# The expert pass written once, with the differences between classes skipped inside each unit

## What was changed

TensorE, ScalarE and VectorE no longer branch to a copy of the pass. The pass of 42 units is written once for the loop and once for the last expert, and what depends on the class is put under conditions inside each unit; a second value, `whole`, tells whether the expert has no folded tile. A unit's wait for its low part is as before one wait ahead of its products, but these are now ordered by kind: all high by high, then low by high, then high by low. With two tiles, several steps of ScalarE and VectorE treat the second before the first.

```diff
-        def tiles_of(cls):
-            return range(1 if cls < 2 else 2)
-
-        def folded(cls):
-
-            return {0: 0, 2: 1}.get(cls)
-
-        def by_class(eng, cls, body):
-
-            with eng.If(cls > 0):
-                with eng.If(cls > 1):
-                    with eng.If(cls > 2):
-                        body(3)
-                    with eng.Else():
-                        body(2)
-                with eng.Else():
-                    body(1)
-            with eng.Else():
-                body(0)
-
         def class_of(eng, e):
             return eng.value_load(cls_i[0:1, bass.ds(e, 1)], min_val=0, max_val=3)
+
+        def whole_of(eng, e):
+            return eng.value_load(cls_i[0:1, bass.ds(e + N_EXP, 1)], min_val=0, max_val=1)
...
-            def step(j, u, cls, last):
+            def step(j, u, cls, whole, last):

                 c, q = u // 4, u % 4
-                up_to = folded(cls)
-                if u < 4 * EC and q == 1:
+                def gate_ready():
                     act.wait_ge(pe_half, gm(j, u + 1))
                     if c:
                         act.wait_ge(S["e_tr"], 2 * EC * j + 2 * c)
-                    for t in tiles_of(cls):
-                        if t == up_to:
-                            act.copy(e_raw[:], ps[:, t, :]).then_inc(S["e_silu"], 1)
-                        else:
-                            ins = act.activation(e_a[:, t, :], ps[:, t, :], ACT.Silu)
-                    if up_to is None:
-                        ins.then_inc(S["e_silu"], 2)
+
+                if u < 4 * EC and q == 1:
+                    with act.If(cls > 0):
+                        with act.If(cls > 1):
+                            gate_ready()
+                            act.activation(e_a[:, 0, :], ps[:, 0, :], ACT.Silu)
+                            with act.If(cls > 2):
+                                act.activation(e_a[:, 1, :], ps[:, 1, :], ACT.Silu).then_inc(S["e_silu"], 2)
+                            with act.Else():
+                                act.copy(e_raw[:], ps[:, 1, :]).then_inc(S["e_silu"], 1)
+                        with act.Else():
+                            gate_ready()
+                            act.activation(e_a[:, 0, :], ps[:, 0, :], ACT.Silu).then_inc(S["e_silu"], 2)
+                    with act.Else():
+                        gate_ready()
+                        act.copy(e_raw[:], ps[:, 0, :]).then_inc(S["e_silu"], 1)
...
                 if u == JOB - 1:
+                    with act.If(cls > 1):
+                        act.wait_ge(pe_half, gm(j, JOB))
+                        for h in range(2):
+                            act.copy(y_hi[1][:, h * C:(h + 1) * C], ps[:, Y_BANK[1][h], :])
                     act.wait_ge(pe_half, gm(j, JOB))
-                    for t in tiles_of(cls):
-                        for h in range(2):
-                            act.copy(y_hi[t][:, h * C:(h + 1) * C],
-                                     ps[:, Y_BANK[t][h], :]).then_inc(S["y_hi_s"], 1 if cls > 1 else 2)
+                    for h in range(2):
+                        act.copy(y_hi[0][:, h * C:(h + 1) * C], ps[:, Y_BANK[0][h], :]).then_inc(S["y_hi_s"], 1)
...
-                if u < 4 * EC and q == 2 and up_to is not None:
-                    act.wait_ge(S["e_tr"], 2 * EC * j + (2 * c + 1))
-                    act.activation(e_a[:, up_to, :], ps[:, 6, :], ACT.Silu).then_inc(S["e_silu"], 1)
+                if u < 4 * EC and q == 2:
+                    with act.If(whole < 1):
+                        with act.If(cls > 1):
+                            act.wait_ge(S["e_tr"], 2 * EC * j + (2 * c + 1))
+                            act.activation(e_a[:, 1, :], ps[:, 6, :], ACT.Silu).then_inc(S["e_silu"], 1)
+                        with act.Else():
+                            act.wait_ge(S["e_tr"], 2 * EC * j + (2 * c + 1))
+                            act.activation(e_a[:, 0, :], ps[:, 6, :], ACT.Silu).then_inc(S["e_silu"], 1)
...
             def expert(j, last):
-                cls = class_of(act, j)
-
-                def body(cls):
-                    for u in range(JOB):
-                        step(j, u, cls, last)
-
-                by_class(act, cls, body)
+                cls, whole = class_of(act, j), whole_of(act, j)
+                for u in range(JOB):
+                    step(j, u, cls, whole, last)
...
                 if u < 4 * EC and q == 3:
+                    with dve.If(cls > 1):
+                        dve.wait_ge(pe_half, gm(j, u + 1))
+                        dve.wait_ge(S["e_silu"], 2 * EC * j + (2 * c + 2))
+                        dve.tensor_tensor(e_a[:, 1, :], ps[:, 3, :], e_a[:, 1, :], ALU.mult)
                     dve.wait_ge(pe_half, gm(j, u + 1))
                     dve.wait_ge(S["e_silu"], 2 * EC * j + (2 * c + 2))
-                    for t in tiles_of(cls):
-                        ins = dve.tensor_tensor(e_a[:, t, :], ps[:, 2 + t, :], e_a[:, t, :], ALU.mult)
-                    ins.then_inc(S["e_ufree"], 1)
+                    dve.tensor_tensor(e_a[:, 0, :], ps[:, 2, :], e_a[:, 0, :], ALU.mult).then_inc(S["e_ufree"], 1)
...
                 if u % 4 == 1 and 4 < u <= 4 * EC + 1:
-                    dve.wait_ge(S["e_hi"], EC * j + c)
                     b0 = 0 if c == EC else 4
                     blk = slice(4 * c - 4, 4 * c)
-                    for t in tiles_of(cls):
-                        turned = ps[:, b0 + t, :].rearrange("p (k s) -> p k s", k=4)
-                        if t == folded(cls):
-                            own = ea_hi[:, blk, t * P + H:(t + 1) * P]
-                            ins = dve.tensor_tensor(own, turned[:, :, H:P], own.bitcast(F32), ALU.subtract)
-                        else:
-                            tt = slice(t * P, (t + 1) * P)
-                            ins = dve.tensor_tensor(ea_lo[:, blk, tt], turned, ea_hi[:, blk, tt].bitcast(F32), ALU.subtract)
-                    ins.then_inc(S["e_lo"], 1)
+                    turned = [ps[:, b0 + t, :].rearrange("p (k s) -> p k s", k=4) for t in range(2)]
+
+                    def high_ready():
+                        dve.wait_ge(S["e_hi"], EC * j + c)
+
+                    def all_low(t):
+                        tt = slice(t * P, (t + 1) * P)
+                        return dve.tensor_tensor(ea_lo[:, blk, tt], turned[t], ea_hi[:, blk, tt].bitcast(F32), ALU.subtract)
+
+                    def own_low(t):
+                        own = ea_hi[:, blk, t * P + H:(t + 1) * P]
+                        return dve.tensor_tensor(own, turned[t][:, :, H:P], own.bitcast(F32), ALU.subtract)
+
+                    with dve.If(cls > 0):
+                        with dve.If(cls > 1):
+                            with dve.If(cls > 2):
+                                high_ready()
+                                all_low(1)
+                            with dve.Else():
+                                high_ready()
+                                own_low(1)
+                        high_ready()
+                        all_low(0).then_inc(S["e_lo"], 1)
+                    with dve.Else():
+                        high_ready()
+                        own_low(0).then_inc(S["e_lo"], 1)
...
-            def products(dst, a_hi, a_lo, b_hi, b_lo, start, stop, own_low):
-
-                pe.matmul(dst, a_hi, b_hi, start=start, stop=False)
-                if not own_low:
-                    pe.matmul(dst, a_lo, b_hi, start=False, stop=False)
-                return pe.matmul(dst, a_hi, b_lo, start=False, stop=stop)
+            def products(g, cls, cells):
+
+
+                pe.wait_ge(lo_done, g + 1)
+                for dst, a_hi, _, b_hi, _, first, _ in cells(0):
+                    pe.matmul(dst, a_hi, b_hi, start=first, stop=False)
+                with pe.If(cls > 0):
+                    for dst, _, a_lo, b_hi, _, _, _ in cells(0):
+                        pe.matmul(dst, a_lo, b_hi, start=False, stop=False)
+                    with pe.If(cls > 1):
+                        for dst, a_hi, _, b_hi, _, first, _ in cells(1):
+                            pe.matmul(dst, a_hi, b_hi, start=first, stop=False)
+                        with pe.If(cls > 2):
+                            for dst, _, a_lo, b_hi, _, _, _ in cells(1):
+                                pe.matmul(dst, a_lo, b_hi, start=False, stop=False)
+                        for dst, a_hi, _, _, b_lo, _, final in cells(1):
+                            pe.matmul(dst, a_hi, b_lo, start=False, stop=final)
+                for dst, a_hi, _, _, b_lo, _, final in cells(0):
+                    last = pe.matmul(dst, a_hi, b_lo, start=False, stop=final)
+                last.then_inc(pe_half, 1)

             def unit(j, u, cls):
                 g, r = gm(j, u), (G_MOE + u) % RING
...
-                    pe.wait_ge(lo_done, g + 1)
                     bh, bl = cols_view(whi[:, r, :], 4), cols_view(wlo[:, r, :], 4)
-                    for t in tiles_of(cls):
+
```

(149 more changed lines are left out.)

## The computation

```python
SEQ = 256; D_MODEL = 1024; N_EXPERTS = 8; TOP_K = 2; D_FF_EXPERT = 3584

def swiglu(h, w_gate, w_up, w_down):
    return (jax.nn.silu(h @ w_gate) * (h @ w_up)) @ w_down

def moe_swiglu(h, w_router, w_gate, w_up, w_down):
    b, s, d = h.shape
    t = h.reshape(b * s, d)
    logits = (t @ w_router).astype(jnp.float32)
    top_vals, top_idx = lax.top_k(logits, TOP_K)
    gates = jax.nn.softmax(top_vals, axis=-1)
    combine = jnp.sum(jax.nn.one_hot(top_idx, N_EXPERTS, dtype=jnp.float32) * gates[..., None], axis=1)
    combine = combine.astype(t.dtype)
    out = jnp.zeros_like(t)
    for e in range(N_EXPERTS):
        out = out + combine[:, e:e + 1] * swiglu(t, w_gate[e], w_up[e], w_down[e])
    return out.reshape(b, s, d)
```

## Baseline

| | |
|---|---|
| time, median of 3 runs | 1746.75 us (1744.51 to 1749.02) |
| the profiled execution's own time | 1743.84 us, span 1742.0 us |
| TensorE busy | 1599.1 us (92%) |
| VectorE busy | 1179.6 us (68%) |
| ScalarE busy | 1036.6 us (60%) |
| HBM read | 422.77 MB |
| chain that ended last | PE 68%, issue 11%, DVE 9%, ACT 7%, DMA 4% |

### One profiled run, no edit

The page is one execution under the profiler, slowest core; times in us unless marked ns, Lnnn a source line. Parts: engine busy times, 40 slices in busy tenths (PEclk is TensorE's granted clock), DMA queues, the critical chain, the costliest instruction groups (busy, mean ns, idle before and its releaser), DMA issues.

```text
span 1742.0 us, 20204 instructions
## 1 busy us (share of the span) xinstructions
PE 1599.1 (92%) x7183; PEld 1260.9 (72%) x7184; DVE 1179.6 (68%) x969; ACT 1036.6 (60%) x958; POOL 29.1 (2%) x35
## 2 busy tenths in 40 slices
PE   8989999999798989998979999969999699998896
PEld 6767888877576678776758888858888577767664
DVE  4534545458976978877975555445554499999797
ACT  5455543348347876776864444434454478888685
POOL 0000000006000000000000000000000000000000
PEclk9968999999889999999989999989999899999899
DMA  9501555534056998997994555536555499999995
GB/s 339 188 31 49 193 192 171 186 115 160 1 206 220 387 397 299 361 322 284 389 386 151 203 202 199 198 130 202 194 198 205 155 344 396 390 390 403 324 390 221
DMA packets 184400, 425.47 MB, mean 244 GB/s; under 512 B 8196, under 2 KB 11444, under 8 KB 184278
## 3 DMA queue, kind: packets, MB, share of 16 engines
q1 hardware_dynamic: 184278, 423.86, 67.8%
HBM read 422.77 MB, written 1.06 MB: 243 GB/s over the span
## 4 chain that ended last, share of the span: by engine, by line
PE 68%; issue 11%; DVE 9%; ACT 7%; DMA 4%; DVEq 1%; SPq 0%; ACTq 0%
PE ps L1598 16%; PE ps L1601 15%; PE ps L1600 7%; PE ps L1245 6%; PE ps L1243 6%; PE ps L1244 6%; DVE wlo L785 6%; ACT whi L500 4%; DMA raw<-in_od_exp_gate_dram 2%; PE ps L1658 2%; PE ps L1285 1%; DVE cv L1018 1%; DMA raw<-in_od_exp_down_dram 1%; PE ps L1678 1%; PE ps L1679 1%
## 5 line engine op out<-in xcount | busy, mean ns | idle before, releaser
L785 DVE TENSOR_TENSOR wlo<-raw,whi 128x2048 fp32r<-128x2048 f32 x399 | 909.5, 2291 | 451.4 <-ACT whi L500 447.0
L500 ACT CAST whi<-raw 128x2048 fp32r<-128x2048 f32 x399 | 762.7, 1913 | 466.3 <-PE ps L1601 295.4
L1598 PE MATMUL ps<-whi,g_hi 128*128 128x512 f32 x1120 | 481.7, 430 | 83.4 <-issue 58.7
L1601 PE MATMUL ps<-wlo,g_hi 128*128 128x512 f32 x1120 | 449.5, 401 | 0.0
L1598 PEld LDWEIGHTS ps<-whi,g_hi 128*128 128x128 f32 x1120 | 215.3, 192 | 159.8 <-issue 69.3
L1601 PEld LDWEIGHTS ps<-wlo,g_hi 128*128 128x128 f32 x1120 | 215.0, 192 | 58.7 <-issue 11.5
L1598 PE MATMUL ps<-whi,ea_hi 128*128 128x512 f32 x560 | 224.8, 401 | 5.8 <-ACT e_a L741 3.5
L1601 PE MATMUL ps<-wlo,ea_hi 128*128 128x512 f32 x560 | 221.1, 395 | 0.0
L1600 PE MATMUL ps<-whi,g_lo 128*128 128x512 f32 x336 | 134.9, 401 | 0.0
L1598 PEld LDWEIGHTS ps<-whi,ea_hi 128*128 128x128 f32 x560 | 105.2, 188 | 38.9 <-DVE wlo L785 10.0
L1601 PEld LDWEIGHTS ps<-wlo,ea_hi 128*128 128x128 f32 x560 | 105.3, 188 | 22.5
(11 more groups left out here) (287 smaller groups left out, 1782.1 us busy)
## 6 DMA issues: line engine op xcount, KB each, us to landing
raw<-in_od_exp_gate_dram SPq DMA_DIRECT2D x112, 1024.0 KB, 6.3
raw<-in_od_exp_up_dram SPq DMA_DIRECT2D x112, 1024.0 KB, 6.2
raw<-in_od_exp_down_dram SPq DMA_DIRECT2D x112, 1024.0 KB, 7.8
raw<-in_ev_w_in_dram SPq DMA_DIRECT2D x12, 1024.0 KB, 11.4
raw<-in_ev_ffn_gate_dram SPq DMA_DIRECT2D x11, 1024.0 KB, 5.0
raw<-in_ev_ffn_up_dram SPq DMA_DIRECT2D x11, 1024.0 KB, 5.0
raw<-in_ev_ffn_down_dram SPq DMA_DIRECT2D x11, 1024.0 KB, 4.8
raw<-in_od_w_in_dram SPq DMA_DIRECT2D x10, 1024.0 KB, 5.1
```

The source lines that it names most:

```text
L500: act.copy(whi[:, r, :], raw[:, s, :]).then_inc(hi_done, 1)
L785: dve.tensor_tensor(wlo[:, r, :], raw[:, s, :], whi[:, r, :].bitcast(F32), ALU.subtract).then_inc(lo_done, 1)
L1598: pe.matmul(dst, a_hi, b_hi, start=start, stop=False)
L1601: return pe.matmul(dst, a_hi, b_lo, start=False, stop=stop)
```

## Measured

The kernel now needs 4.5% more time.

| | before | after |
|---|---|---|
| time, median | 1746.25 us (1744.51 to 1749.02) | 1825.84 us (1823.76 to 1827.3) |
| ratio, 95% interval | | 1.0453 (1.0435 to 1.0471) |
| span of the profiled execution | 1742.0 us | 1825.5 us |
| TensorE busy | 1599.1 us | 1636.6 us |
| VectorE busy | 1179.6 us | 1183.4 us |

What follows compares the result with a forecast made beforehand. Two limits alternate: TensorE alone with two tiles; TensorE, VectorE and transfers all near full with one folded tile. Sum: 1746.75 - 45 (holes) - 5 (clock) + 18 (branches) = 1715 us, range 1690 to 1750.

Steps and rivals of the forecast that it cites:

- The holes: TensorE's waits where the expert changes, read as fetching a far copy: six make 54.3 us, 45 us of it expected gone.
- the last expert's jump: Entry to the last expert's pass, which stays a separate copy, so its TensorE wait was not counted as removed.
- The clock: TensorE's lower clock level in the first matmuls after a hole: five recoveries give back about 1 us each, 5 us.
- Its argument for the cause: Between 1480 and 1540 us one-tile experts follow each other, the same copy runs again, and TensorE shows no hole.
- The price of the skips: Branches in each unit of experts bound by TensorE: 0.1 to 0.2 us over 3 x 42 units, 18 us added.
- The strongest way to the other side: Each skip empties TensorE's instruction stream, 0.5 us in each of 336 units: 168 us, time 1865 us; slower given 0.14.
- a slack of 0.8 us a unit: In the other experts eight products leave TensorE some 0.8 us of 2.7 a unit, which absorbs the branches.

## Looking back

### Why the prediction was wrong

**Main cause.** The change made the kernel slower because ScalarE had to reload its table of functions 182 times in the expert pass, 1283 ns each, where it had done so 14 times. The changed kernel takes 1825.84 us; with one small Silu put ahead of the pass, which leaves no table load inside it, the same kernel takes 1682.03 us. The loads cost 143.8 us, and the rest of the change brings 63.7 us. The other way round, the kernel before with nothing but about as many loads forced into it, by two tiny activations in every four units of gate and up, took 1910.72 us instead of 1745.77 us.

**How the loads came about.** The casts ran under whatever set was loaded: they followed Exp and Sqrt without a load of their own in the kernel with forced loads, and Silu in the one with Silu's set loaded once. Silu needs its own set. Nobody writes the loads: they are put in when the program is built. In a straight copy for one class, one load of Silu's set served all that followed. With Silu under a condition, the code behind the condition may be reached with it or without it; the next cast there has a load in front, Silu's set is lost by it, and the next Silu loads it again: three loads in every four units of an expert of one folded tile. The expert of one whole tile shows that this is settled by the program and not by what ran. It skips the second Silu of every four units, and a load stands behind that condition all the same, although only casts have run since the load before (kernel after):

```profile
668.09 0.60 ACT L718 ACTIVATE e_a<-ps 128x512 f32<-128x512 f32 x1
668.71 1.28 ACT L483 ACT_TABLE_LOAD   x1
670.00 1.91 ACT L483 CAST whi<-raw 128x2048 fp32r<-128x2048 f32 x1
673.22 1.91 ACT L483 CAST whi<-raw 128x2048 fp32r<-128x2048 f32 x1 [1.31 <-PE ps L1630]
675.14 1.28 ACT L483 ACT_TABLE_LOAD   x1
```

The casts carry 112 loads, two for each of the 56 groups of four units, whatever the class; conditions that hold only copies (the second tile's `ea_hi`) have none behind them. With Silu's set loaded once on the way in, every way through the conditions keeps it, and all loads inside the pass disappeared. The trace of before had the hint: its timeline has a load ahead of the first cast of a copy, behind a branch (the idle time in front is ScalarE's, 4.29 us):

```profile
1380.21 1.28 ACT L500 ACT_TABLE_LOAD   x1 [4.29 <-issue]
```

The Trainium skill, in "ScalarE: Activation LUTs", section "What ACT_TABLE_LOAD costs", gives about 1283 ns for a load and about 1380 ns more for a drain. The first figure agrees with the trace, 1283 ns. The drain does not show here: the Silu starts 1.29 us after its load does, and three loads lengthened four units by 15.01 - 10.98 = 4.0 us, 1.3 us a load.

**Why they hurt only some experts.** Experts of two tiles are bound by TensorE (60 us busy of 60). ScalarE was busy 38.83 and 29.80 us of 60 in two stretches there, loads included, so the loads had no effect: these experts took 221.6 and 216.6 us with and without them. In an expert of one folded tile four units take 10.98 us without the loads and 15.01 with them. Even without the loads nothing has much room there: ScalarE is busy 52.09 us of 60, VectorE 55.62, TensorE 56.40, at 400 GB/s, and 3 x 1.28 us more of ScalarE do not fit. The Silu also stands on the way of TensorE, which waited for it 29 times and 94.4 us in all, up to 3.6 us each, against 15.2 us with the table held.

**The holes, right and too small.** The prediction said that TensorE's standstills at a change of expert (54.3 us, up to 13.4 us each) come from jumping to a far copy of the pass and would go, for 45 us and 5 us of clock. They went, and were worth 62.8 us: with the table held and only TensorE put back to four copies, the kernel took 1744.81 us instead of 1682.03. Its stops at the entries to a copy, the last expert's included, are 4.11, 5.89, 7.13, 12.06, 13.69, 13.36 and 5.24 us, 61.5 us together; written once, TensorE has no stop above 4 us in the whole pass. The prediction had kept the last expert's jump as a cost. The clock was set too low as well: behind such a hole the first matmul takes 0.79 us, the lower of the two levels, and the first eight lose 1.7 us where 1 us was allowed; the mean granted clock was 0.955 with the copies and 0.977 without. Stops and clock come to more than 62.8 us; experts of one folded tile win some of it back: expert 5 took 109.7 us with the copies and 112.3 us without.

Its argument for the cause was weaker than it read. It took an unbroken run through two experts of one tile as the sign that a repeated copy costs nothing, but between the two experts of two tiles, the same class twice, the old kernel stood 13.37 us all the same. The last section shows what sets the two apart.

**The price of the skips, wrong.** 18 us were set down for branches in the experts bound by TensorE. Four units of two tiles take 20.86 us with the skips and 20.86 us with copies, and from Silu to Silu four units of one whole tile take 11.64 us in both. The term is zero within what can be seen. The strongest way to the other side was also put there (each skip emptying TensorE's stream of instructions, 168 us). The time did go that way, but for a reason that the prediction does not name.

**The step that failed.** The sum went through TensorE alone and let a slack of 0.8 us a unit in the experts of one tile absorb all the rest; ScalarE's work was taken as unchanged, at no cost. The runs showed 168 more table loads in it, worth 143.8 us. It counted the matmuls that the change leaves alike, and did not count ScalarE's instructions, though that engine was at 52.57 us of 60 in just those experts. By the runs the changed kernel is 1745.8 - 62.8 (TensorE written once) - 1.0 (ScalarE and VectorE written once with the table held, within noise) + 143.8 (the loads) = 1825.8 us. These are differences between four measured kernels, so that they add up is no proof by itself; the prediction had 50 for the first, 18 the wrong way for branches, and nothing for the last.

### What to carry to other kernels

When code with an activation function moves under a run-time condition, count ScalarE's table loads in the built program before and after: behind each join the build may take the loaded set as unknown, as it did here. If one set serves everything in the region, run one small activation of it ahead of the region, so that every way in and through carries the same set. Writing a loop body once with short skips is then a real gain over one copy per class, here 3.6%, and its branches were hidden even where TensorE was the limit.

### What the runs showed that was not expected

The instruction queue that the page calls q8 tells that the holes are not a matter of how much code is fetched. Before:

```profile
q8 instruction: 75, 1.23, 0.3%
```

After:

```profile
q8 instruction: 112, 1.84, 0.4%
```

The numbers are packets, MB, and the time of the packets as a share of 16 engines' span. Queue 8 follows the form of TensorE's program: 112 packets in both kernels that have it written once, 75 with TensorE alone in four copies. Written once, TensorE fetches half as much code again, presumably since it also passes over what it skips, and yet stands still less.

The same queue tells why one jump made no hole. In the kernel before, these are its packets in the hole from 1372.03 to 1385.48 us, in the expert of two tiles ahead of it (1160 to 1372 us), and in the first of two experts of one folded tile behind it (1386 to 1498 us):

```profile
q8 instruction: 3, 0.05, 1.5%
q8 instruction: 9, 0.15, 0.3%
q8 instruction: 2, 0.03, 0.1%
```

In the second of those experts (1498 to 1609 us) the queue moved nothing at all, and the jump to it cost TensorE next to nothing:

```profile
1497.10 0.50 PE L1598 MATMUL ps<-whi,g_hi 128*128 128x512 f32 x1 [0.20 <-DVE wlo L785]
```

So the copy for one folded tile, once in, ran again without being fetched, while the longer copy for two tiles was fetched anew even when the same class came twice, and TensorE stood 13.37 us. How long a copy may be for this, no run here shows. The Trainium skill says in "Runtime: NRT & Kernel Launch", section "Instruction fetch mechanics", that fetching runs ahead in sequence only, and that a branch to code outside the pages at hand has to wait for them. The runs agree: TensorE stopped for 4.1 to 13.7 us at the jumps that were followed by fetching, 0.20 us at the one that was not, and for nothing that can be seen at the short skips.
